# Two layers of a hybrid decoder on one core: the stage boundaries worked in two token parts

## The edit

Every boundary is worked in two parts of the tokens (columns 0 to 271, and the rest). The last pair of the product before computes both slabs for the first part, and then both for the second. The closing norm, the residual and the sum of squares of the opening norm are taken part by part, first both residuals and then both openings; the split of the next pair's weights stands between them on VectorE. The next pair takes the first part of all tiles and then the second, with all three passes of a tile together. The closing norm has coefficients in a tile of its own (coef_post), made ahead of the last pair. In the dense channel mixer the first half of the features writes its result where it added to zeros, so a clearing of the tile falls away. At the end of the kernel, the second gather of expert results waits for the first gather, on shared semaphores.

Parts, columns and names of the three boundaries (their first lines, and the chosen tiles after which VectorE adds the rest of the last pair):

```diff
+        BOUNDARY = {(0, 1): 0, (1, 0): 1, (1, 1): 2}
+        OPENS = ((POST_MIX, PRE_FFN), (POST_FFN, PRE_MIX), (POST_MIX, PRE_FFN))
+        PARTS = (slice(0, HALF), slice(HALF, SEQ))
+        PART_ENDS = (slice(0, HALF), slice(HALF, T))
+        REST_AT = {1: 0, 5: 1}
+        def half_norm(b, opens, half):
+            return (4, 8, 14)[b] + 2 * opens + half
```

ScalarE:

```diff
+            def half_factor(b, opens, half):
+                to = rstd[:, half * HALF:(half + 1) * HALF]
+                act.wait_ge(stat_done, half_norm(b, opens, half))
+                st.step(nc.scalar.activation(to, sums(OPENS[b][opens])[:, half, :], ACT.Ln, scale=1.0 / D, bias=con("eps")))
+                st.settle()
+                nc.scalar.activation(to, to, ACT.Exp, scale=-0.5).then_inc(rstd_ready, 1)
+            def boundary(b, L, nth, shift, src, last, ahead):
+                rows = rows_needed(L, nth)
+                def square(half, k, of):
+                    nc.scalar.activation(sq[:, k, PART_ENDS[half]], of[:, k, PART_ENDS[half]], ACT.Square
+                                         ).then_inc(sq_ready if half else sq_a, 1)
+                def square_x(half, k):
+                    if half:
+                        act.wait_ge(x_ready, (2 * L + nth - 1) * KT + k + 1)
+                    else:
+                        act.wait_ge(x_a, b * KT + k + 1)
+                    square(half, k, x)
+                for s in range(2):
+                    act.wait_ge(half_added, 2 * b + s + 1)
+                    square(0, KT - 2 + s, src)
+                half_factor(b, 0, 0)
+                if ahead:
+                    hi(last + 1, 0, SLAB)
+                for k in range(KT):
+                    if k == KT - 1:
+                        half_factor(b, 0, 1)
+                    square_x(0, k)
+                    if k in REST_AT:
+                        s = REST_AT[k]
+                        act.wait_ge(taken[s], last + 2)
+                        square(1, KT - 2 + s, src)
+                for k in range(KT):
+                    if k == 2:
+                        half_factor(b, 1, 0)
+                        if ahead:
+                            hi(last + 1, 1, SLAB)
+                    square_x(1, k)
+                if narrow_of(L, nth):
+                    w, _ = narrow_of(L, nth)
+                    nc.scalar.copy(narrow_parts(w)[:, :, 0, :], w.rearrange("p (k n) -> p k n", k=KT)
+                                   ).then_inc(narhi_ready, 1)
+                bias = mod[:, L, shift:shift + KT, 0:1]
+                scaled = {}
+                for half in range(2):
+                    cols = PARTS[half]
+                    made, base, upper_made = (t_ready, (2 * L + nth) * KT, hhi_ready) if half else (t_a, b * KT, hhi_a)
+                    def whole(k):
+                        act.wait_ge(made, base + k + 1)
+                        nc.scalar.activation(h_hi[:, k, cols], sq[:, k, cols], ACT.Identity, bias=bias[:, k]
+                                             ).then_inc(upper_made, 1)
+                    def scale(k):
+                        act.wait_ge(made, base + k + 1)
+                        st.step(nc.scalar.activation(sq[:, k, cols], sq[:, k, cols], ACT.Identity, scale=coef[:, k, 0:1],
+                                                     bias=bias[:, k]))
+                        scaled[k] = st.base + st.n
+                    def upper(k):
+                        act.wait_ge(act_steps, scaled[k])
+                        nc.scalar.copy(h_hi[:, k, cols], sq[:, k, cols]).then_inc(upper_made, 1)
+                    for k in range(KT):
+                        (scale if rows else whole)(k)
+                        if half == 1 and k == 0:
+                            act.wait_ge(smp_ready, 2 * L + nth + 1)
+                            nc.scalar.copy(h_hi[:, :, SEQ:T], smp).then_inc(hhi_ready, 1)
+                        if rows and k:
+                            upper(k - 1)
+                        if half == 0 and k == 3:
+                            half_factor(b, 1, 1)
+                    if rows:
+                        upper(KT - 1)
```

VectorE:

```diff
-            def residual(L, idx, gain, gate, src, old, scaled):
-                coefficients(L, gain, gate, False)
-                dve.wait_ge(rstd_ready, NORMS * L + idx + 1)
-                times_rstd_samples(src)
-                link(v.tensor_tensor(x[:, :, SEQ:T], smp, old[:, :, SEQ:T], ALU.add))
+            def residual(b, half, src, old, beside):
+                cols = PARTS[half]
+                dve.wait_ge(rstd_ready, half_norm(b, 0, half))
+                if half:
+                    times_rstd_samples(src, coef_post)
+                    link(v.tensor_tensor(x[:, :, SEQ:T], smp, old[:, :, SEQ:T], ALU.add))
                 made = []
                 for k in range(KT + 1):
                     if k < KT:
-                        st.step(v.tensor_tensor(scaled[:, k, 0:SEQ], src[:, k, 0:SEQ], rstd[:, 0:SEQ], ALU.mult))
+                        st.step(v.tensor_tensor(sq[:, k, cols], src[:, k, cols], rstd[:, cols], ALU.mult))
                         made.append(st.base + st.n)
                     if k:
                         dve.wait_ge(dve_steps, made[k - 1])
-                        v.scalar_tensor_tensor(x[:, k - 1, 0:SEQ], scaled[:, k - 1, 0:SEQ], coef[:, k - 1, 0:1],
-                                               old[:, k - 1, 0:SEQ], ALU.mult, ALU.add).then_inc(x_ready, 1)
+                        v.scalar_tensor_tensor(x[:, k - 1, cols], sq[:, k - 1, cols], coef_post[:, k - 1, 0:1],
+                                               old[:, k - 1, cols], ALU.mult, ALU.add).then_inc(x_ready if half else x_a, 1)
+                    beside(k)
+            def open_half(b, L, nth, half, shift):
+                cols = PARTS[half]
+                rows = rows_needed(L, nth)
+                base = 2 * L + nth
+                made, upper_made, done = (t_ready, hhi_ready, h_ready) if half else (t_a, hhi_a, h_a)
+                if half:
+                    dve.wait_ge(x_ready, base * KT)
+                else:
+                    dve.wait_ge(x_a, (b + 1) * KT)
+                dve.wait_ge(rstd_ready, half_norm(b, 1, half))
+                def scaled(k):
+                    if rows:
+                        v.tensor_tensor(sq[:, k, cols], x[:, k, cols], rstd[:, cols], ALU.mult).then_inc(made, 1)
+                    else:
+                        v.scalar_tensor_tensor(sq[:, k, cols], x[:, k, cols], coef[:, k, 0:1], rstd[:, cols], ALU.mult,
+                                               ALU.mult).then_inc(made, 1)
+                def lower(k):
+                    if half:
+                        dve.wait_ge(upper_made, base * (KT + 1) + (1 if k == 0 and not rows else k + 2))
+                    else:
+                        dve.wait_ge(upper_made, b * KT + k + 1)
+                    upper = h_hi[:, k, cols].bitcast(F32)
+                    if rows:
+                        v.tensor_tensor(h_lo[:, k, cols], sq[:, k, cols], upper, ALU.subtract).then_inc(done, 1)
+                    else:
+                        v.scalar_tensor_tensor(h_lo[:, k, cols], sq[:, k, cols], mod[:, L, k + shift * KT, 0:1], upper,
+                                               ALU.add, ALU.subtract).then_inc(done, 1)
+                scaled(0)
+                if half:
+                    times_rstd_samples(x)
+                    v.tensor_tensor(by_seq(smp), by_seq(smp), over(mod[:, L, shift * KT:(shift + 1) * KT, 1:NM], TS),
+                                    ALU.add).then_inc(smp_ready, 1)
+                scaled(1)
+                scaled(2)
+                if half:
+                    dve.wait_ge(hhi_ready, base * (KT + 1) + (1 if rows else 2))
+                    link(v.tensor_tensor(h_lo[:, :, SEQ:T], smp, h_hi[:, :, SEQ:T].bitcast(F32), ALU.subtract))
+                for k in range(KT):
+                    if k + 3 < KT:
+                        scaled(k + 3)
+                    lower(k)
+            def boundary(b, L, nth, shift, src, old, last, ahead):
+                def add_part(s, half):
+                    n = KT - 2 + s
+                    if half:
+                        used(last, s)
+                    else:
+                        dve.wait_ge(half_done, 2 * b + s + 1)
+                    cols = PART_ENDS[half]
+                    ins = v.tensor_tensor(src[:, n, cols], src[:, n, cols], ps[:, 2 * s + half, 0:HALF], ALU.add)
+                    ins.then_inc(taken[s] if half else half_added, 1)
+                for s in range(2):
+                    add_part(s, 0)
+                def rest(k):
+                    if k in REST_AT:
+                        add_part(REST_AT[k], 1)
+                residual(b, 0, src, old, rest)
+                residual(b, 1, src, old, lambda k: None)
+                if ahead:
+                    for s in range(2):
+                        lo(last + 1, s, SLAB)
+                if narrow_of(L, nth):
```

(148 more changed lines are left out.)

123 lines of the change are left out of this document (61 added, 62 removed).

## The program it belongs to

```python
for i in range(DEPTH):
    h = _rmsnorm(x, norm_pre_mix[i]) * (1.0 + sc1) + sh1
    mix, na, nb, ns = _token_mixer(h, ...)
    x = x + g1 * _rmsnorm(mix, norm_post_mix[i])
    h = _rmsnorm(x, norm_pre_ffn[i]) * (1.0 + sc2) + sh2
    f = _swiglu(h, wg, wu, wd) if i % 2 == 0 else _moe_swiglu(h, router, wg, wu, wd)
    x = x + g2 * _rmsnorm(f, norm_post_ffn[i])
```

## Baseline

| What | Value |
|---|---|
| time, median of 3 (lowest to highest) | 2027.22 us (2025.87 to 2030.94) |
| the profiled execution's own time; its span | 2031.29 us; 2029.7 us |
| TensorE (PE) busy | 1906.4 us, 94% of the span |
| VectorE (DVE) busy | 1239.6 us, 61% |
| ScalarE (ACT) busy | 816.8 us, 40% |
| GpSimd (POOL) busy | 223.0 us, 11% |
| share of the chain that ended last | PE 85%, DVE 4%, DMA 4%, issue 4%, ACT 2% |

### One profiled run, no edit

The page is one execution under the profiler, slowest core; times in us unless marked ns, Lnnn a source line. Parts: engine busy times, 40 slices in busy tenths (PEclk is TensorE's granted clock), DMA queues, the critical chain, the costliest instruction groups (busy, mean ns, idle before and its releaser), DMA issues.

```text
span 2029.7 us, 35509 instructions
## 1 busy us (share of the span) xinstructions
PE 1906.4 (94%) x13108; PEld 1711.7 (84%) x13108; DVE 1239.6 (61%) x1807; ACT 816.8 (40%) x997; POOL 223.0 (11%) x310
## 2 busy tenths in 40 slices
PE   4999999998999999997999999996599999999994
PEld 3889999996999999986889999995487787888884
DVE  3678667645433233336777676646556557888886
ACT  4232222443322122224323222525355556777774
POOL 3101322100000000002102222100100000000020
PEclk8999999999999999997999999997699999999997
DMA  9742433254333333325624332424457567999994
GB/s 342 249 167 94 136 134 124 99 213 154 104 134 134 112 134 128 118 79 210 240 97 146 133 116 103 153 73 163 171 164 251 190 209 267 367 378 381 383 385 174
DMA packets 146385, 375.95 MB, mean 185 GB/s; under 512 B 9680, under 2 KB 46992, under 8 KB 145792
## 3 DMA queue, kind: packets, MB, share of 16 engines
q1 hardware_dynamic: 119824, 274.61, 39.0%
q0 software_dynamic: 26480, 100.23, 13.6%
HBM read 339.01 MB, written 35.80 MB: 185 GB/s over the span
## 4 chain that ended last, share of the span: by engine, by line
PE 85%; DVE 4%; DMA 4%; issue 4%; ACT 2%; POOL 1%; DVEq 0%; POOLq 0%; ACTq 0%; SPq 0%
PE ps L1977 36%; PE ps L1985 18%; PE ps L2304 15%; PE ps L2325 4%; DMA rawr<-w_gu 2%; PE ps L2020 1%; PE ps L2170 1%; DMA adaw<-w_ada 1%; PE ps L2030 1%; PE ps L1999 1%; PE ps L2172 1%; PE ps L2156 1%; DVE wlr L1810 1%; PE ps L2052 1%; POOL wreg L773 0%
## 5 line engine op out<-in xcount | busy, mean ns | idle before, releaser
L1977 PE MATMUL ps<-h_hi,whi 128*128 128x272 f32 x2304 | 484.4, 292 | 7.1 <-DVE h_lo L1268 7.1
L1977 PE MATMUL ps<-h_lo,whi 128*128 128x272 f32 x2304 | 480.4, 290 | 0.0
L1977 PEld LDWEIGHTS ps<-h_hi,whi 128*128 128x128 f32 x2304 | 365.7, 190 | 38.4 <-ACT whi L817 20.1
L1810 DVE TENSOR_TENSOR wlr<-rawr,whr 128x2048 fp32r<-128x2048 f32 (+1 forms) x162 | 322.0, 1993 | 119.3 <-ACT whr L1073 115.5
L1216 DVE TENSOR_TENSOR wlo<-raw,whi 128x1024 fp32r<-128x1024 f32 (+1 forms) x180 | 226.7, 1260 | 240.9 <-ACT whi L817 239.4
L1977 PEld LDWEIGHTS ps<-h_lo,whi 128*128 128x128 f32 x2304 | 364.2, 189 | 0.0
L817 ACT CAST whi<-raw 128x1024 fp32r<-128x1024 f32 (+1 forms) x180 | 193.6, 1076 | 349.4 <-PE ps L1985 344.1
L1073 ACT CAST whr<-rawr 128x2048 fp32r<-128x2048 f32 (+1 forms) x162 | 269.0, 1668 | 153.6 <-PE ps L2325 85.0
L1985 PE MATMUL ps<-h_hi,wlo 128*128 128x272 f32 x2304 | 311.7, 288 | 0.0
L1985 PEld LDWEIGHTS ps<-h_hi,wlo 128*128 128x128 f32 x2304 | 297.8, 188 | 0.0
L2304 PE MATMUL ps<-whr,hu_hi 128*128 128x512 f32 (+1 forms) x432 | 167.6, 388 | 6.9 <-DVE yu L1874 4.5
(11 more groups left out here) (420 smaller groups left out, 2652.9 us busy)
## 6 DMA issues: line engine op xcount, KB each, us to landing
rawr<-w_gu SPq DMA_DIRECT2D x90, 1024.0 KB, 9.1
adaw<-w_ada POOLq DMA_DIRECT2D x48, 1024.0 KB, 8.8
rawr<-w_dn SPq DMA_DIRECT2D x54, 768.0 KB, 10.0
raw<-w_mix SPq DMA_DIRECT2D x64, 512.0 KB, 3.7
raw<-w_gu SPq DMA_DIRECT2D x44, 512.0 KB, 3.6
raw<-w_out SPq DMA_DIRECT2D x32, 512.0 KB, 3.7
y_rows<-tables POOLq DMA_DIRECT2D x26, 512.0 KB, 2.9
raw<-w_xbc SPq DMA_DIRECT2D x24, 512.0 KB, 4.0
```

Source lines behind the costliest of these rows:

```text
L1810: v.tensor_tensor(ring_group(wlr, g).rearrange("p k s c -> p s k c"), raw_group(g), ring_group(whr, g).bitcast(F32).rearrange("p k s c -> ...
L1977: mm(ps[:, 2 * s + half, 0:HALF], whi[:, s, k * P:(k + 1) * P], a[:, k, half * HALF:(half + 1) * HALF], start=(n < 2), stop=False)
```

## On the chip

Run time went down by 0.58%.

| | before | after |
|---|---|---|
| time, median of 6 (lowest to highest) | 2028.55 us (2024.85 to 2030.94) | 2015.55 us (2013.19 to 2020.33) |
| the profiled execution's own time; its span | 2031.29 us; 2029.7 us | 2013.19 us; 2011.6 us |

The ratio after to before is 0.9942, with a 95% interval of 0.9927 to 0.9956: the change took off 0.58%, some 12 to 13 us.

The account below looks back on a forecast made before the run. VectorE and ScalarE, taking turns, were taken to set the end of each boundary gap. The first matmul 8 us earlier, less stalls and lowered clock, left 3, 6 and 1 us won, 10 in all: 2017 us, range 2008 to 2025.

Parts of the forecast that it names:

- The mechanism: At the boundaries, the closing norm's wait goes under the last pair's second half (6 to 8 us), the opening norm's under a residual.
- The price of the narrow operations: At a boundary, 256-wide VectorE operations still take 0.42 us against 0.69: 14 us for two residual parts, 16 for two openings.
- The first matmul of the next stage: At the boundaries, it comes about 17 us after the last slab instead of 25, 8 us earlier before deductions.
- The stall at the last pair: TensorE needs both slabs' upper weights at once and the second's cast starts late: 1.4 us lost at each boundary.
- The stall of 1.5 us forecast behind the first opening pair: At the first boundary, the next pair frees both its slabs together, costing another 1.5 us.
- By boundary: Gains after deductions: 3 us at the first boundary, 6 at the second, 1 at the third, 10 us in all.
- the opening pair run in part at the lowered clock: After the gap, the next pair runs behind VectorE, partly at the lowered clock (0.72 over the gap); no separate cost given.
- The third boundary: Only 1 us won there, because ScalarE's two passes per tile hold the pace.
- The strongest way to a slower kernel: Doubled short operations cost VectorE and ScalarE more than the waits gave, stalls stay: 2034 us; slower by over 0.3%, chance 0.08.

## Afterwards

### Why the prediction was right, and which of its terms were off

- The mechanism held. The forecast was that VectorE and ScalarE, in turns, set when the next stage starts, and that working in two token parts puts the wait for the closing norm under the second half of the last pair and the wait for the opening norm under the other part's residual. The main cause of the 12 to 13 us gained is the first of these: with the first part's closing sum moved behind the whole pair, and nothing else changed, the kernel took 2036.1 instead of 2015.6 us. VectorE then waited 7.93, 10.21 and 7.93 us for the factor instead of 3.92, 4.67 and 3.92, which is 13.5 us on the path. Of the rest, 4.3 us are read from the trace as a lowered clock at the second boundary, in the opening pair and behind the time steps; the remainder was not taken apart. The wait for the opening norm, 4.21 us at the second boundary before, is gone from the trace after; what that is worth was not measured by itself.

- The price of the narrow operations was nearly right. The forecast had 14 us for the two residual parts and 16 for the two openings. At the second boundary the residuals took 6.9 and 7.0 us, without the wait between them, and the openings 14.6 us (918.41 to 932.97), against 11.7 and 12.4 before. A VectorE product of 512 columns takes 0.68 us, of 272 columns 0.43 and of 240 columns 0.40, so some 0.15 us of each do not depend on the width:

```profile
914.73 0.68 DVE L1306 TENSOR_TENSOR wreg<-f,wreg 128x512 f32<-128x512 f32 x1
...
902.14 0.43 DVE L1393 TENSOR_TENSOR wreg<-f,wreg 128x272 f32<-128x272 f32 x1
...
911.37 0.40 DVE L1393 TENSOR_TENSOR wreg<-f,wreg 128x240 f32<-128x240 f32 x1
```

(the first row from the kernel before, the others from the kernel after). The Trainium skill, "VectorE: DVE Perf Modes", section "The TRN2 errata — SBUF-src ops pay a fixed extra latency per instruction", gives a fixed term of about 150 cycles for an operation, an estimate of 0.16 us at the 0.96 GHz that the page states. By that the trace agrees. On the path a doubled operation costs less than this, since the next one starts before it ends: start to start, product and residual of one tile take 1.27 us whole, and 0.76 and 0.70 us in two parts, so that a split tile costs 0.19 us more and the eight of a boundary 1.5 us.

- The first matmul of the next stage was forecast 17 us after the last pair instead of 25, and with the stall at that pair taken off 6.6 us earlier. It came 16.8, 15.6 and 16.2 us after the pair. Counted from the end of the slab ahead of the pair it came at 31.9, 35.4 and 31.3 us instead of 37.0, 42.7 and 37.0, which is 5.1, 7.3 and 5.8 us earlier. The forecast left out that the pair itself grows: beyond its stall it is 1.6, 1.5 and 1.6 us longer, and 1.2 of that are the six matmuls of the closing sum in its middle (898.10 to 899.28 at the second boundary).

- The stall at the last pair, forecast as 1.4 us at each boundary, was 1.41, 1.73 and 1.41 us. With the wait moved to the second slab's own matmuls the kernel took 2011.1 us, 4.4 us less. The stall of 1.5 us forecast behind the first opening pair, whose two slabs come free together, was 1.29 us.

- By boundary the forecast was 3, 6 and 1 us won. The two traces show 3.0 and 11.7 us won and 1.6 lost. That the sum of 10 came near the measured 13 is in part luck: two terms were off by 5.7 and 2.6 us, in opposite directions. At the second boundary 7.3 us are the earlier first matmul, 2.4 a shorter opening pair and 3.0 a shorter stretch behind the time steps, and 1.0 was lost between these two. So the term that was most off is the clock of the second one. The forecast had the opening pair run in part at the lowered clock; the granted clock was 1.00 there. In the kernel before, the pair ran at 0.84 and the matmuls behind the time steps at 0.59, some of them at 1.2 GHz instead of 2.4; after, both run at 1.00, and the slab behind the time steps ends 8.6 us after the first matmul there instead of 11.6. So 3.0 us were won in a place that the forecast did not look at. How firm they are is open: in the trace of the kernel with the stall removed, whose order there is the same, these matmuls ran at 0.80 and the slab ended after 10.1 us. That the clock alone is worth something is shown by the kernel before with its idle TensorE time filled with unused matmuls: 4.5 us faster, ratio 0.9977.

- The third boundary was forecast to gain 1 us and lost 1.6. The step that was wrong is to count the earlier first matmul as a gain there. The router's matmuls started 5.8 us earlier than before, counted from the end of the slab ahead of the last pair, but the last of them ended 46.3 us behind that slab instead of 45.9. ScalarE needs two passes over a tile there, as the forecast said, but two effects were left out: ScalarE also makes the second part's factor between the tiles of the first, and the second part's matmuls have to wait for the samples.

The router's matmuls at the third boundary of the kernel after, with the idle time ahead of them:

```profile
1379.35 0.29 PE L2282 MATMUL ps<-h_hi,nar 128*16 128x272 f32 x1 [1.97 <-DVE h_lo L1429]
...
1382.56 0.41 PE L2282 MATMUL ps<-h_hi,nar 128*16 128x272 f32 x1 [1.02 <-DVE h_lo L1429]
...
1388.70 0.41 PE L2282 MATMUL ps<-h_hi,nar 128*16 128x272 f32 x1 [2.57 <-DVE h_lo L1429]
```

and ScalarE in the same stretch:

```profile
1379.98 0.41 ACT L922 CAST h_hi<-wreg 128x272 fp32r<-128x272 f32 x1
1380.29 0.47 ACT L859 ACTIVATE wreg<-ps,cst 128x272 f32<-128x272 f32 x1
1380.79 0.43 ACT L861 ACTIVATE wreg<-wreg 128x272 f32<-128x272 f32 x1
1381.13 0.60 ACT L916 ACTIVATE wreg<-wreg,mod,coef 128x272 f32<-128x272 f32 x1
```

TensorE stood idle for 1.02 us, in which ScalarE made the factor (1380.29 and 1380.79), and for 2.57 us between the parts. It has too little to do per tile there (two matmuls in each part) for an early start to be worth anything; what counts is when the last tile is opened. This explains why nothing was won, but only 0.4 us of the loss. Another 0.9 us lie in the eight small matmuls behind the router that turn its results to rows of tokens. They and the last router matmul ahead of them, in the kernel before and in the kernel after, with a window over the eight in each (1.00 and 0.50 are the granted clock):

```profile
1409.69 0.54 PE L2052 MATMUL ps<-h_lo,nar 128*16 128x272 f32 x2
1411.11 1.05 PE L2066 MATMUL ps<-fold,wreg 16*128 16x8 f32 x8 [0.88 <-DVE wreg L1294]
...
1393.92 0.43 PE L2282 MATMUL ps<-h_lo,nar 128*16 128x272 f32 x1
1395.23 1.87 PE L2294 MATMUL ps<-fold,wreg 16*128 16x8 f32 x8 [0.87 <-DVE wreg L1380]
...
1411.10:1412.20 1.10, 1.09 (x10) 1.07 (x10) 0.93 (x6) 0.00 (x0) 0.00 (x0) 1.00 0.02 7
...
1395.20:1397.10 1.90, 1.87 (x9) 1.85 (x10) 1.34 (x8) 0.00 (x0) 0.00 (x0) 0.50 0.00 0
```

Before, the router's 32 matmuls filled 8.3 of 8.9 us, and the clock was at its full rate behind them; after, the same 32 are spread over 15.1 us and fill 9.6 of them, and it was at half rate behind them. The eight took 1.87 us in all four traces with the new order and 1.05 in both with the old one. The last 0.3 us lie between there and the transposition. All this is read from the traces; the third boundary was not run in its old order by itself.

- The strongest way to a slower kernel was said to be that the short operations cost more than the waits gave and that the stalls stay. With the overlap of the closing sum taken away, so that the costs stay and the waits are not hidden, the kernel did become slower than before: 2036.1 us, where 2034 had been named. The nearness of the two figures is chance, since the lowered clock that is part of it was not in that sum.

### What to carry to other kernels

Where a stage ends in a chain of other engines (norm, residual, next norm) while the matrix engine waits, split the independent axis in two and order the last matmuls by part, so that the chain starts under the second half; the gain is the length of the wait hidden, here 4.0 to 5.5 us at each boundary, less what the doubled operations cost, here 1.5 us for a residual of eight tiles. Put each wait at the first matmul that needs it: the wait for both slabs at the head of the pair cost 4.4 us. In this kernel splitting paid where the next stage has much matrix work per tile to start early on, and at the one boundary where the next step needs all tiles and has almost none it lost 1.6 us, more than half of it by the lowered clock behind the spread matmuls.

### What the runs showed of the hardware that was not expected

A gap can cost more than its length. In the kernel before, behind conditioning matmuls (their weights have 32 columns) and an idle time of 2.07 us, the granted clock from 958.0 to 966.3 was 0.59, though the pair a few us earlier had ended at the full rate. The idle time alone does not decide it: in the kernel with the wait for the second slab moved to that slab's own matmuls it was 0.37 us in the same place, behind the same conditioning matmuls, and the clock from 940.4 to 949.0 was 0.80. Start to start, a matmul of 272 columns took 0.227 us at 1.2 GHz and 0.125 us at 2.4 GHz. The Trainium skill, "TensorE: Matmul & The Clock Gate", section "Part 1: The HAM clock gate (the "warmup" mystery)", gives the columns divided by 1.2 GHz while the array is cold, and by 2.4 GHz plus 2.5 ns once it is warm: estimates of 0.227 and 0.116 us. The trace agrees with the first and is 9 ns over the second, and the measurement decides; where the 9 ns come from no run here shows.

Filling the idle time with unused matmuls helped the kernel before by 4.5 us. In the kernel whose closing sum stands behind the whole pair it did not bring the next stage's first matmul forward: in that trace a group of unused matmuls began at 920.40, and the sums that the chain waits for went on only behind it, at 923.71.
